# Next projection's first weights cast ahead of the residual sums, and both row tiles summed ahead of both norms behind the retrievals

### What does this kernel compute?

```python
def second_block(x, ...):
    for i in range(DEPTH):                                   # DEPTH = 2
        h = rms_norm(x, norm_g[i, 0]) * (1.0 + sc1) + sh1
        y = hgrn2_mixer(h, ...) if i % 2 == 0 else rglru_mixer(h, ...)
        x = x + g1 * y                                       # residual of a mixer
        h = rms_norm(x, norm_g[i, 1]) * (1.0 + sc2) + sh2
        x = x + g2 * peer_ffn(h, ...)                        # residual of a retrieval
    return rms_norm(x, final_g)

def peer_ffn(h, w_q, sub_keys, u_tab, v_tab):
    q = (h @ w_q).reshape(B, S, PEER_HEADS, 2, PEER_DQ // 2)
    ...                                                      # scores, two top 16, softmax
        act = jax.nn.gelu(jnp.einsum('thkd,td->thk', u, hx).astype(jnp.float32))
        return jnp.einsum('thk,thkd->td', g * act, v_tab[idx])
```

### What was edited?

The weight chunks of the handover are made ahead of everything else in it, on both engines. The class of the tail says what comes then. Where `together` is false (`OutProjection`, `HgOut`, `Lru`), row tile 0 is summed and normed, then row tile 1. Where it is true (`ExpertOutputs`), both row tiles are summed first and then both are normed; ScalarE makes all squares and then both roots. `stage_final` follows the same order.

```diff
@@ class Handover, act
-        self.act_squares(act, 0)
-        self.act_root(act, 0)
         self.product.act_first(act)
-        self.act_squares(act, 1)
-        self.act_root(act, 1)
+        self.act_norms(act)
+
+    def act_norms(self, act):
+        if self.tail.together:
+            for t in range(TT):
+                self.act_squares(act, t)
+            for t in range(TT):
+                self.act_root(act, t)
+        else:
+            for t in range(TT):
+                self.act_squares(act, t)
+                self.act_root(act, t)
@@ class Handover, dve
-        self.tail.dve_residual(dve, link, 0)
-        self.dve_diagonal(dve, link, 0)
         self.product.dve_first(dve)
-        self.tail.dve_residual(dve, link, 1)
-        self.dve_diagonal(dve, link, 1)
+        if self.tail.together:
+            for t in range(TT):
+                self.tail.dve_residual(dve, link, t)
+            for t in range(TT):
+                self.dve_diagonal(dve, link, t)
+        else:
+            for t in range(TT):
+                self.tail.dve_residual(dve, link, t)
+                self.dve_diagonal(dve, link, t)
@@ class OutProjection, class HgOut, class Lru
+    together = False
@@ class ExpertOutputs
+    together = True
@@ stage_final, scalar
-            for t in range(TT):
-                hand.act_squares(act, t)
-                hand.act_root(act, t)
+            hand.act_norms(act)
```

### What did one profiled run look like?

The page is one execution under the profiler, slowest core; times in us unless marked ns, Lnnn a source line. Parts: engine busy times, 40 slices in busy tenths (PEclk is TensorE's granted clock), DMA queues, the critical chain, the costliest instruction groups (busy, mean ns, idle before and its releaser), DMA issues. The chain is left out here.

```text
span 2467.3 us, 46378 instructions
## 1 busy us (share of the span) xinstructions
PE 2294.8 (93%) x15836; PEld 1997.5 (81%) x15836; DVE 1769.4 (72%) x3162; ACT 1233.7 (50%) x1967; POOL 311.4 (13%) x289
## 2 busy tenths in 40 slices
PE   7979988987999999998999998699999999899997
PEld 7647756963699999996888887579999999788886
DVE  5764774766458887886776768466888888666776
ACT  4543543555444456554445444634446555444544
POOL 0000000000000000003443430100000000333442
PEclk9989999998999999998999999899999999999999
DMA  7554554756247776656777785234776664877775
GB/s 206 193 205 119 184 216 138 264 214 263 98 144 225 231 215 211 185 180 194 242 239 241 242 249 202 102 120 157 227 226 219 198 187 149 258 242 241 239 243 164
DMA packets 247734, 497.92 MB, mean 202 GB/s; under 512 B 58040, under 2 KB 134072, under 8 KB 244304
## 3 DMA queue, kind: packets, MB, share of 16 engines
q1 hardware_dynamic: 247632, 496.55, 62.8%
HBM read 461.82 MB, written 34.65 MB: 201 GB/s over the span
## 5 line engine op out<-in xcount | busy, mean ns | idle before, releaser
L2651 PE MATMUL psum<-split_operands 128*128 128x512 f32 x3072 | 701.0, 391 | 20.5 <-ACT split_operands L2630 20.5
L2651 PEld LDWEIGHTS psum<-split_operands 128*128 128x128 f32 x3072 | 579.3, 189 | 141.7 <-ACT split_operands L2630 20.8
L2389 PE MATMUL psum<-split_operands 128*128 128x256 f32 x4096 | 542.6, 285 | 8.9 <-ACT split_operands L2423 8.8
L2389 PEld LDWEIGHTS psum<-split_operands 128*128 128x128 f32 x4096 | 509.6, 192 | 10.4 <-ACT split_operands L2423 10.4
L2615 POOL TENSOR_TENSOR arena<-arena,residual_gates 128x256 f32 (+1 forms) x256 | 287.9, 1124 | 1644.9 <-DMA residual_gates<-expert_activations 1644.9
L2642 DVE TENSOR_TENSOR split_operands<-weights_ring,split_operands 128x1024 fp32r<-128x1024 f32 x256 | 315.3, 1232 | 201.3 <-ACT split_operands L2630 201.3
L2630 ACT CAST split_operands<-weights_ring 128x1024 fp32r<-128x1024 f32 x256 | 269.5, 1053 | 348.0 <-PE psum L2651 346.4
L2466 DVE TENSOR_TENSOR split_operands<-weights_ring,split_operands 128x1024 fp32r<-128x1024 f32 x256 | 313.1, 1224 | 101.6 <-ACT split_operands L2423 100.8
L325 PE MATMUL psum<-split_operands 128*128 128x256 f32 x2496 | 308.9, 285 | 8.0 <-DVE split_operands L341 5.5
L325 PEld LDWEIGHTS psum<-split_operands 128*128 128x128 f32 x2496 | 303.7, 193 | 15.1 <-DVE split_operands L341 8.5
L2393 PE MATMUL psum<-split_operands 128*128 128x256 f32 x2048 | 288.4, 284 | 0.0
(11 more groups left out here) (320 smaller groups left out, 2025.4 us busy)
## 6 DMA issues: line engine op xcount, KB each, us to landing
weights_ring<-in_peer_u_dram SPq DMA_DIRECT2D x256, 512.0 KB, 3.6
weights_ring<-in_peer_v_dram SPq DMA_DIRECT2D x256, 512.0 KB, 4.3
expert_activations<-residual_gates SPq DMA_DIRECT2D x256, 128.0 KB, 1.8
residual_gates<-expert_activations SPq DMA_DIRECT2D x256, 128.0 KB, 4.0
split_words<-in_w_ada_dram SPq DMA_DIRECT2D x20, 768.0 KB, 6.6
weights_ring<-in_w_in_dram SPq DMA_DIRECT2D x6, 2048.0 KB, 8.5
weights_ring<-in_hg_w_in_dram SPq DMA_DIRECT2D x5, 2048.0 KB, 8.2
arena<-in_hg_w_in_dram SPq DMA_DIRECT2D x5, 2048.0 KB, 8.0
```

The source lines that it names most:

```text
L2389: nc.tensor.matmul(K.ps[:, 4 + b, 0:SEQ], u_t[:, b, 0, k], h[:, wh, k], start=(k == 0 and wh == 0), stop=False)
L2651: return K.nc.tensor.matmul(K.ps[:, 4 + 2 * t + half], g[:, s, w, t * P:(t + 1) * P], vs[:, s % 2, wv, half * 512:(half + 1) * 512], start ...
```

### How fast was the old version?

| | before |
|---|---|
| median of 3 runs | 2471.93 us |
| profiled execution, its own time | 2469.02 us |
| its span | 2467.3 us |
| TensorE matmul busy | 2294.8 us (93%) |
| VectorE busy | 1769.4 us (72%) |
| ScalarE busy | 1233.7 us (50%) |
| mean granted TensorE clock | 0.971 |

### What happened to the run time?

Run time stayed within half a per cent, down by 0.16%.

The kernel after takes 2467.88 us, the median of 22 runs, against 2471.37 us for the kernel before over as many. One of the 22 runs took 10641.92 us, for a reason that is not known; the ratio leaves it out as a slow run. That ratio, taken over the single runs and not from the two medians, is 0.9984, 95% interval 0.9978 to 0.9990: between 2.5 and 5.4 us of 2471 are saved (2471.37 x 0.0010 and x 0.0022). Its profiled execution has a span of 2465.3 us at a granted clock of 0.973.

What follows compares the result with a forecast made beforehand. TensorE is busy 93% of the span; the change acts in six short handovers, where VectorE and ScalarE set the end. Terms 1.7 + 0.4 + 0.2 - 1.0 + 0.7 = 2.0 us saved, giving 2470 us, range 2463 to 2476.

Steps and rivals of the forecast that it cites:

- The time and its side: Whole kernel: 2470 us, range 2463 to 2476; chances 0.07 faster by over 0.3%, 0.89 within, 0.04 slower.
- The order behind `HgOut`: Behind `HgOut`: with weight rests made in the wait ahead of tile 0, last sum starts about when product ends; 1.7 us saved.
- The clock behind `HgOut`: Second transposes behind `HgOut`: TensorE idles less before them, so they may run at the higher clock; about 0.4 us saved.
- Behind the first retrieval: There, weight rests push sums about 0.7 us; first transposes no longer hide under tile 1's sums; about 1.0 us lost.
- Behind `Lru` and the two `OutProjection`s: In these handovers the last product piece arrives as late as VectorE takes it now; 0.2 us saved in all.
- The end: Program end: saves the wait for tile 0's squares and table load, less the second tile's root; about 0.7 us.
- The rival: Several handovers: first weight loads land after the product's end, VectorE holds up sums by some microseconds each; 2480 us, chance 0.04.

### Why was the prediction right, and where its sum fell short?

The main cause of the measured gain (2467.88 us against 2471.37, ratio 0.9984) is the handover behind `HgOut`, the first layer's mixer product. The stretch from its first sum to the first copy of scores behind it shrank from 36.49 to 32.65 us. With the new order there alone the stretch was 32.64 us; with the order of before put back there alone it was 36.46 us, and the kernel's ratio to before was 1.0001 (0.9992 to 1.0010). The 3.84 us have two parts. 1.67 us are the order: VectorE no longer makes four weight rests (2.50 us) between TensorE's product and the second row tile's sums. 2.17 us are TensorE's clock, which the shorter gap kept up: 0.50 us up to the first scaling, and 1.67 us behind it.

- **The time and its side.** The forecast was 2470 us, within 0.3%, with a gain of about 2 us; the time was 2467.88 us, inside the stated 2463 to 2476, and the gain 3.5 us by the medians. By the ratio's interval it is 2.5 to 5.4 us, so the forecast gain was too small. The range was wide enough to hold the kernel before itself (2471.37 us), so that the time lay in it says little; the single terms are the test.
- **The order behind `HgOut`, forecast as 1.7 us.** This held. The last sum started 1.86 us after TensorE had left the product for the first transposes, and now starts 0.20 us after it, 1.66 less. With the order of before and TensorE given filler products in the gap (identity times identity, whose results nothing uses), so that its clock stayed up, the stretch was 34.32 us; the kernel after has 32.65, 1.67 less.
- **The clock behind `HgOut`, forecast as 0.4 us. This is the term that was mis-sized.** The words were that the second transposes "may run at the higher clock"; they did, in 2.05 us instead of 3.78. The filler products alone, with nothing moved on the other engines, shortened the stretch by 2.17 us. Only 0.50 us of that shows at the first scaling. The other 1.67 us lie in the first products of the projection behind the transposes, which the forecast did not look at. The granted clock tells it; each row is a stretch of 5 us, with busy time and count of each engine, granted clock, DMA share and GB/s. First before, then after:

```profile
655.00:660.00 5.00, 5.00 (x25) 5.00 (x25) 2.99 (x7) 1.22 (x3) 0.00 (x0) 0.51 0.82 326
```

```profile
655.00:660.00 5.00, 4.80 (x41) 4.62 (x40) 4.11 (x10) 2.75 (x7) 0.00 (x0) 1.00 1.05 413
```

Before, TensorE was busy in all of these 5 us and got through 25 instructions at a granted clock of 0.51, so nearly all of it at 1.2 GHz; after, 41 instructions at 1.00, which is 2.4 GHz. It had been without work for 3.23 us ahead of the second transposes before, and for 1.58 us after. The Trainium skill, in "TensorE: Matmul & The Clock Gate", part 1, describes these two levels and says that the slow one is the default, which activity releases; the traces agree, as the filler products were enough to keep the fast one.
- **Behind the first retrieval, forecast as 1.0 us lost.** The size held. The first scaling comes 16.11 us after the start of the retrieval's last rest instead of 15.18, 0.93 later, and the first projected block is copied 0.79 us later. The forecast's steps are in the trace: the first sum 0.71 us later, and the first transposes no longer under the second tile's sums. One step of its arithmetic is missing: it put the start of the second transposes 1.4 us later (1494.5 against 1493.11) and then took 1.0 us as lost, without saying what gives the difference back. With the row tiles taken in turn there, but the weights still first, the stretch was 31.95 us instead of 33.39; with filler products that kept the clock up it was 31.25 us, and the two transposes 3.84 us long instead of 6.34. So the loss is the exposed first transposes, made dearer by the low clock (6.34 us for both against 3.84) after 7.09 us without work. These are readings of single traces; the timed runs do not tell the three kernels apart (ratios to before 0.9984, 0.9978 and 0.9978, with overlapping intervals).
- **Behind `Lru` and the two `OutProjection`s, forecast as 0.2 us.** Measured 0.17 us behind `Lru` and nothing that can be told behind the other two: the last piece of the product sets the pace.
- **The end, forecast as 0.7 us saved.** Measured 0.88 us (12.38 instead of 13.26). ScalarE's table load is still waited for once, 1.28 us; the Trainium skill's "ScalarE activation tables: per-element evaluation and per-set limits", section "What a function is on this engine", gives 1283 ns for one, and the trace agrees.
- **The rival, weight loads that land late and hold up the sums.** It did not occur. Behind the retrieval, where there is least room, the first cast ran 0.12 us after ScalarE's last one there ended, and behind `HgOut` VectorE still had 8.89 us of idle time ahead of the first sum. Loads did land late behind the two `OutProjection`s, where ScalarE waited 5.64 and 7.72 us for them, but that ended early enough: VectorE then still waited 3.58 and 2.81 us for TensorE before the first sum. Behind `Lru` it waited 1.76 us.

With the clock's 2.17 us in place of 0.4, the forecast sum is 1.7 + 2.2 + 0.2 - 1.0 + 0.7 = 3.8 us, against 4.1 us from the four stretches and 3.5 us from the medians. What stays open: the filler products behind `HgOut` alone gave no gain that the timed runs show (ratio 1.0001, 0.9991 to 1.0010). The split into 1.67 and 2.17 us rests on single traces, though the stretch is 32.64 to 32.65 us in all four traces of kernels with the new order there, and 36.46 to 36.49 us in the two of the old order without filler.

### What carries over to other kernels?

Move work that needs only early data into a wait for another engine, ahead of what ends the wait, not behind it. When that shortens an idle gap of TensorE, look past the first instruction behind the gap: the clock is paid for in everything that TensorE does until it rises again; here that was 2.17 us, of which the first result behind the transposes showed 0.50. And where two tiles pass through two engines in turn, grouping the steps by kind takes the first tile's step on the second engine out from under the second tile's work: here this lost 1.44 us behind the retrieval (one trace with the tiles in turn against one with them grouped), while at the end of the program, where no transposes follow, the grouped order gained 0.88 us.

### What did the runs show of the hardware that was not expected?

A gap of 1.57 or 1.58 us behind busy work left TensorE's clock up (second transposes 2.05 us), one of 3.23 us did not (3.78 us). In the trace of before the granted clock was 1.00 until 653 us and 0.54 from 653 to 654, so it fell some 2 us into the gap, which began at 650.96, and was full again after 660. Behind the retrieval in the order of before, with 3.74 to 3.75 us and then 2.03 to 2.04 us without work, the second transposes took 3.50 us in one trace, 3.43 in another and 3.78 in a third, of kernels that do not differ there. The stretch took 32.60, 32.53 and 33.95 us with them: when the clock rises after the same gaps is not the same in each execution, and this alone moves a handover by 1.4 us.
